# Expert lists made by one scatter and one read back, x fetches that pass over empty places, and the expert bias added by VectorE

**Profile.** One profiled execution on the slowest core, in us unless ns is written; L12 is line 12 of the kernel. 1 busy time (PEld: TensorE's weight loads), 2 busy tenths in 40 slices (PEclk: granted clock), 3 DMA queues, 4 the chain that ended last, 5 costly groups with the idle time before them and its releaser, 6 DMA issues. The chain is left out here.

```text
span 2659.7 us, 55822 instructions
## 1 busy us (share of the span) xinstructions
PE 2483.8 (93%) x24306; PEld 1570.6 (59%) x24306; DVE 1042.5 (39%) x1703; ACT 640.1 (24%) x1147; POOL 196.5 (7%) x174
## 2 busy tenths in 40 slices
PE   7989987999999999999999899789798799899998
PEld 6658855344444444444444478467677677788887
DVE  5575344322222222222222344557555434422233
ACT  4353331000000000000000232456454223422222
POOL 0002000100000000001100200001221000000000
PEclk9989998999999999999999899999999899899999
DMA  5344312999999999999999732521101223122220
GB/s 204 111 178 139 111 42 102 414 416 417 416 417 416 417 416 416 416 416 416 416 416 416 299 114 80 190 72 43 45 4 47 111 91 127 56 102 95 95 95 32
DMA packets 125173, 586.96 MB, mean 221 GB/s; under 512 B 15824, under 2 KB 29776, under 8 KB 80400
## 3 DMA queue, kind: packets, MB, share of 16 engines
q1 hardware_dynamic: 99952, 539.07, 51.1%
q10 hardware_dynamic: 18176, 24.98, 2.7%
q0 software_dynamic: 6912, 20.98, 2.1%
HBM read 564.00 MB, written 20.97 MB: 220 GB/s over the span
## 5 line engine op out<-in xcount | busy, mean ns | idle before, releaser
L1254 PE MATMUL psum<-weight_ring,expert_xT 128*32 128x512 f32 x3120 | 343.0, 596 | 6.8 <-DVE expert_xT L1337 6.8
L368 DVE TENSOR_TENSOR w_low<-weight_ring,w_high 128x2048 fp32r<-128x2048 f32 (+1 forms) x92 | 213.4, 2321 | 322.9 <-ACT w_high L363 322.5
L1254 PE MATMUL psum<-more_weights,expert_xT 128*32 128x512 f32 x3024 | 336.6, 593 | 2.4 <-DVE expert_xT L1337 2.4
L1301 ACT ACTIVATE sigmoid<-gate 128x768 f32<-128x768 f32 x32 | 27.0, 843 | 991.3 <-DVE gate L1343 991.3
L1254 PEld LDWEIGHTS psum<-weight_ring,expert_xT 128*32 128x32 f32 x3120 | 102.0, 111 | 240.4 <-issue 238.9
L363 ACT CAST w_high<-weight_ring 128x2048 fp32r<-128x2048 f32 (+1 forms) x88 | 166.6, 1893 | 289.4 <-PE psum L402 144.4
L1254 PEld LDWEIGHTS psum<-more_weights,expert_xT 128*32 128x32 f32 x3024 | 95.4, 110 | 198.0 <-issue 191.9
L1343 DVE TENSOR_SCALAR gate<-psum 128x768 f32<-128x768 f32 x32 | 30.7, 958 | 451.8 <-PE psum L1260 451.8
L1274 PE MATMUL psum<-more_weights,expert_hT 128*32 128x256 f32 x3168 | 176.8, 379 | 1.5 <-DVE expert_hT L1361 1.5
L1216 POOL DMA_INDIRECT expert_x<-hidden,index x96 | 98.3, 1024 | 1060.0 <-DVE index L1326 855.6
L1274 PE MATMUL psum<-weight_ring,expert_hT 128*32 128x256 f32 x2976 | 166.3, 379 | 0.0
(11 more groups left out here) (537 smaller groups left out, 3910.9 us busy)
## 6 DMA issues: line engine op xcount, KB each, us to landing
weight_ring<-in_w_gu SPq DMA_DIRECT2D x130, 1024.0 KB, 17.4
more_weights<-in_w_gu SPq DMA_DIRECT2D x126, 1024.0 KB, 17.7
more_weights<-in_w_down SPq DMA_DIRECT2D x66, 1024.0 KB, 18.9
weight_ring<-in_w_down SPq DMA_DIRECT2D x62, 1024.0 KB, 18.2
weight_ring<-in_w_in SPq DMA_DIRECT2D x35, 1024.0 KB, 5.8
weight_ring<-in_w_ada SPq DMA_DIRECT2D x24, 1024.0 KB, 4.9
weight_ring<-in_w_ffn_in SPq DMA_DIRECT2D x22, 1024.0 KB, 4.8
expert_table<-expert_y ACTq DMA_DIRECT2D x128, 96.0 KB, 7.0
```

The costliest lines, as they stand in the source:

```text
L368: self.m.nc.vector.tensor_tensor(low, w, high.bitcast(F32), ALU.subtract).then_inc(self.ready.sem, 1)
L1254: ins = T.matmul(ps[j][part(q), :], xT[:, j, k, :], w[:, :, q, :], start=(k == 0), stop=False)
L1301: nc.scalar.activation(s[:, :, :], g[:, :, :], ACT.Sigmoid, scale=1.702).then_inc(sig_done.sem, 1)
```

**Timings so far.**

- time, median of 3 runs: 2670.55 us (2666.36 to 2670.84)
- the profiled execution: its own time: 2661.5 us
- the profiled execution: span, first to last instruction: 2659.7 us
- busy time of TensorE: 2483.8 us, 93% of the span
- busy time of VectorE, ScalarE, GpSimd: 1042.5, 640.1 and 196.5 us
- bytes moved by DMA: 586.96 MB, mean 221 GB/s
- mean granted TensorE clock: 0.973 of full speed

**Reference program.**

```python
logits = xt @ w_router + b_router                    # 512 tokens, 32 experts
top_val, top_idx = lax.top_k(logits, 4)              # every token goes to 4 experts
gates = jax.nn.softmax(top_val, axis=-1)
...
def expert_block(args):                              # for every expert, on its tokens
    tok, g, e = args
    xb = xt[tok]                                     # rows of 1024 floats
    hb = clamped_swiglu(xb @ w_gu[e] + b_gu[e])      # 1024 -> 2048 -> 1024
    yb = hb @ w_down[e] + b_down[e]
    return yb * g[:, None]
```

**Change tried.** The lists of all the experts are made once, in DRAM, in the tensor `expert_lists` of 32 x 96 places with two floats each (4 x token, gate).

- In `project_and_route`, GpSimd, which had nothing to do in that block, writes a filling pair into all 3072 places: the first float is at least 2048, beyond the last row of `hidden` seen as 2048 quarter rows.
- `Slots.make` also computes for each pair of token and expert its row in the lists. POOL scatters the 2048 pairs by 16 indirect DMAs of 128 pairs of 8 bytes. They stand in POOL's order behind the fetches of experts 0 and 1 and ahead of that of expert 2.
- ScalarE waits for all the scatters behind the sigmoid of expert 0 and reads the lists back by four DMAs, one for each quarter of the partitions, into `list_held`. The lists lie by place in DRAM and the partition is the place within its group, so each run of the read is one pair, 8 bytes.
- VectorE waits for that read in expert 1, behind `swiglu(1)` and ahead of `copy_y(0)` and `turn_h(1)`, and makes all the indices `rows_at` in one instruction. From expert 3 on, POOL fetches by these, with a bound that skips the empty places, as soon as the transposes of the expert before are done. For experts 0 to 2 the lists are still made one by one.
- The bias: TensorE makes it once for each expert, in 4 matmuls into bank ps7, in the middle of the gate-and-up units (k == 4). ScalarE copies it to `bias_rows`, and VectorE adds it while it empties the banks, then clamps in place: four instructions where there were two.

```diff
+            pool.wait_ge(index_ready.sem, index_ready.at(1))
+            gather()
+            pool.wait_ge(lists_made.sem, lists_made.at(1))
+            for t in range(NT):
+                for k in range(TOPK):
+                    nc.gpsimd.indirect_dma_start(listing, bass.IndirectOffsetOnAxis(ap=late.rows[:, t, k:k + 1], axis=0), late.pairs[:, t, k, :], None,
+                                                 bounds_check=E * CAP - 1, oob_is_err=False).then_inc(scattered.sem, 16)
+            pool.wait_ge(index_ready.sem, index_ready.at(2))
+            gather()
+            pool.wait_ge(lists_ready.sem, lists_ready.at(1))
+            for e in range(3, E):
+                pool.wait_ge(x_ready.sem, x_ready.at(NR * e))
+                for j in range(NR):
+                    nc.gpsimd.indirect_dma_start(x[:, j, :], None, hidden, bass.IndirectOffsetOnAxis(ap=rows_at[:, NR * e + j:NR * e + j + 1], axis=0),
+                                                 bounds_check=NQ * S - 1, oob_is_err=False).then_inc(gathered[j].sem, 16)
...
-                    if k == GUN - 1:
+                    if k == 4:
                         pe.wait_ge(sel_ready.sem, e + sel_ready.at(1))
+                        for q in range(NQ):
+                            ins = T.matmul(ps[7][part(q), :], sel[:, :], by_quarters(bias[:, :])[:, :, q, :], start=True, stop=True)
+                        ins.then_inc(bias_done.sem, 1)
...
-                    if k == GUN - 1:
-                        for j in range(NR):
-                            for q in range(NQ):
-                                ins = T.matmul(ps[j][part(q), :], sel[:, :], by_quarters(bias[:, :])[:, :, q, :], start=False, stop=True)
-                        ins.then_inc(gu_done.sem, 1)
+                ins.then_inc(gu_done.sem, 1)
...
-                gate_up(GUN, e, e, lambda: make_list(e))
+                gate_up(GUN, e, e)
...
             def sigmoid(e):
+                act.wait_ge(bias_done.sem, e + bias_done.at(1))
+                nc.scalar.copy(shares[:, :], ps[7][:, :]).then_inc(bias_copied.sem, 1)
...
             sigmoid(0)
+            act.wait_ge(scattered.sem, scattered.at(16 * NT * TOPK))
+            for q in range(NQ):
+                act.dma_start(held[part(q), :, :], listing.rearrange("(n i) w -> i n w", i=ROUND)).then_inc(lists_held.sem, 16)
...
+                dve.wait_ge(bias_copied.sem, e + bias_copied.at(1))
                 dve.wait_ge(gu_done.sem, e + gu_done.at(1))
-                V.tensor_scalar(g[:, :, :], gate_up_banks[:, :, 0:QD], 7.0, None, ALU.min).then_inc(gate_ready.sem, 1)
-                V.tensor_scalar(u[:, :, :], gate_up_banks[:, :, QD:2 * QD], 7.0, -7.0, ALU.min, ALU.max).then_inc(gu_freed.sem, 1)
+                share = lambda i: shares[:, i * QD:(i + 1) * QD].unsqueeze(1).to_broadcast([P, NR, QD])
+                V.tensor_tensor(g[:, :, :], gate_up_banks[:, :, 0:QD], share(0), ALU.add).then_inc(gate_step.sem, 1)
+                V.tensor_tensor(u[:, :, :], gate_up_banks[:, :, QD:2 * QD], share(1), ALU.add).then_inc(gu_freed.sem, 1)
+                dve.wait_ge(gate_step.sem, e + gate_step.at(1))
+                V.tensor_scalar(g[:, :, :], g[:, :, :], 7.0, None, ALU.min).then_inc(gate_ready.sem, 1)
+                dve.wait_ge(gu_freed.sem, e + gu_freed.at(1))
+                V.tensor_scalar(u[:, :, :], u[:, :, :], 7.0, -7.0, ALU.min, ALU.max).then_inc(up_step.sem, 1)
...
-            with dve.Fori(1, LAST) as e:
-                next_index(e)
-                marks(bass.ds(e + 2, 1))
+            next_index(1)
+            leave_banks(1)
+            turn_x(2)
+            mark(slice(2, 3))
+            swiglu(1)
+            dve.wait_ge(lists_held.sem, lists_held.at(16 * NQ))
+            V.tensor_scalar(rows_at[:, :], held[:, :, 0], quarter[:, :], None, ALU.add).then_inc(lists_ready.sem, 1)
+            copy_y(0)
+            turn_h(1)
+            with dve.Fori(2, LAST) as e:
...
+        @block.gpsimd
+        def _(pool):
+            Q = nc.gpsimd
+            Q.memset(pads[:, :, 1], 0.0)
+            pool.wait_ge(loaded.sem, loaded.at(LOADS))
+            Q.tensor_scalar(pads[:, :, 0], tokf[0:ROUND, 0:1].to_broadcast([ROUND, E * NR]), float(NQ), float(NQ * S), ALU.mult, ALU.add
+                            ).then_inc(pad_made.sem, 1)
+            pool.wait_ge(pad_made.sem, pad_made.at(1))
+            pool.dma_start(listing.rearrange("(n i) w -> i n w", i=ROUND), pads[:, :, :]).then_inc(lists_filled.sem, 16)
+            pool.wait_ge(lists_filled.sem, lists_filled.at(16))
```

More of the change, by code:

```diff
@@ L1146, in list_rows, with experts @@
     return last
-def experts(m, st, lists, members, late, bias, eye, table, hidden):
+def experts(m, st, lists, members, late, bias, eye, table, hidden, listing):
     nc, ps, ring = m.nc, m.ps, m.ring
@@ L1157, in experts @@
     sel = sb("sel_gu", [96, ROUND], BF16)
-    ix, oc, iota, tok, lf, quarter = lists
+    ix, oc, iota, tok, lf, quarter, _ = lists
+    held, rows_at = sb("list_held", [P, E * NR, 2]), sb("list_index", [P, E * NR], I32)
+    shares = sb("bias_rows", [P, 512])
     part = lambda q: slice(ROUND * q, ROUND * q + ROUND)
@@ L1368, in _ @@
             marks(slice(2, 3))
-            late(dve)
+            late.make(dve, lists_made)
             leave_banks(0)
@@ L3344, with __init__ @@
 class Slots:
-    def __init__(self, m, place, idf, oh, rank, tot, gates, slots, flag, dense):
+    def __init__(self, m, place, tokf, idf, oh, rank, tot, gates, slots, flag, dense):
         self.m, self.tables, self.dense = m, (idf, oh, rank, tot, gates, slots, flag), dense
@@ L3352, in __init__, with make @@
         self.sf, self.so, self.of = place(0, "slots_f", [NT, TOPK]), place(0.125, "slots_pair", [2, NT, TOPK]), place(0.375, "over", [1])
+        self.tokf, self.pairs, self.rows, self.past = tokf, place(0.5, "list_pairs", [NT, TOPK, 2]), place(0.75, "list_rows", [NT, TOPK], I32), \
+            place(0.875, "list_past", [2, NT, TOPK])
         self.step, = stage_signals(m, "small_step")
-    def make(self, dve):
+    def make(self, dve, made):
         V, (idf, oh, rank, tot, gates, slots, flag), sf, so, of = self.m.nc.vector, self.tables, self.sf, self.so, self.of
@@ L3369, in make @@
         step_(V.tensor_reduce(sf[:, :, :], oh[:, :, :, :], AX.X, ALU.add))
+        past, pairs = self.past, self.pairs
+        tokens = self.tokf[:, :].rearrange("p (t n) -> p t n", n=2)
+        step_(V.tensor_reduce(past[:, 0, :, 0:1].rearrange("p t k -> p (t k)"), tokens, AX.X, ALU.add))
+        V.tensor_scalar(pairs[:, :, :, 0], past[:, 0, :, 0:1].to_broadcast([P, NT, TOPK]), float(NQ), None, ALU.mult).then_inc(self.step.sem, 1)
+        V.tensor_copy(pairs[:, :, :, 1], gates[:, 0, :, :]).then_inc(self.step.sem, 1)
+        V.tensor_scalar(past[:, 1, :, :], sf[:, :, :], float(CAP), float(2 * E * CAP), ALU.is_ge, ALU.mult).then_inc(self.step.sem, 1)
+        n[0] += 3
+        dve.wait_ge(self.step.sem, self.step.at(n[0]))
+        step_(V.scalar_tensor_tensor(past[:, 0, :, :], idf[:, :, 0:TOPK], float(CAP), sf[:, :, :], ALU.mult, ALU.add))
+        V.tensor_tensor(self.rows[:, :, :], past[:, 0, :, :], past[:, 1, :, :], ALU.add).then_inc(made.sem, 1)
         V.tensor_scalar(flag, of[:, :], float(CAP), None, ALU.is_gt).then_inc(self.step.sem, 1)
@@ L3381, in make, with project_and_route @@
         self.step.end(n[0])
-def project_and_route(m, o, split, place, top, hidden):
+def project_and_route(m, o, split, place, top, hidden, listing):
     nc, ps = m.nc, m.ps
@@ L3793, in program @@
                     cross_attention(m, st3, q, kT, vm, x, split)
-                lists, ranked = project_and_route(m, x, split, place, (eye, gates, members), hidden)
+                listing = nc.dram_tensor("expert_lists", (E * CAP, 2), F32).ap()
+                lists, ranked = project_and_route(m, x, split, place, (eye, gates, members), hidden, listing)
                 dense = place(8, "dense_gates", [NT, E])
-                late = Slots(m, place, *ranked, gates, slots, flag[:, :], dense).make
+                late = Slots(m, place, lists[-1], *ranked, gates, slots, flag[:, :], dense)
         if upto < 4: return finish(m)
@@ L3802, in program @@
             with ExitStack() as st2:
-                experts(m, st2, lists, members, late, bias, eye[0:96, :], table, hidden)
+                experts(m, st2, lists, members, late, bias, eye[0:96, :], table, hidden, listing)
             x = mix_place.pair(0, "mix_hT", KD)
```

26 lines of the change are left out of this document (14 added, 12 removed).

**Estimate beforehand.** TensorE was taken as the bound, the DMA engines 11 us behind. 31.5 + 2.2 + 1.6 - 28.3 = +7.0 us on the profiled 2661.5 gave 2668.5; with the runs' median 9.05 us higher, 2677.5, range 2657 to 2696.

**After the run.** Change in run time: +0.43%.

The changed kernel takes 2680.85 us, the median of 9 runs, against 2664.56 us for the kernel before beside it. The ratio on record is 1.0043, with a 95% interval of 1.0026 to 1.006, that is 11.5 us (7 to 16) more; the two medians alone lie 16.3 us apart, so the size is known to some us only. One run of 3668 us is left out as disturbed. The profiled execution took 2681.45 us, with a span of 2679.7 and a mean granted clock of 0.961. The forecast was 2677.5 in a range of 2657 to 2696, and slower was the likeliest sign.

A forecast was written before the change was run, and what follows sets the result against it.

The forecast's parts named there:

- TensorE's saving: In the experts, no list calls (0.49 us a turn) and 4 bias matmuls for 12 (0.44 us): together 28.3 us.
- The stop: TensorE stands still ahead of expert 1's down product, from about 537 to 568.6, for the lists' read: 31.5 us.
- VectorE waits for this read: In expert 1 VectorE waits for the lists ahead of `copy_y(0)` and `turn_h(1)`, holding up TensorE's down product at 537.1.
- the draining: Once TensorE stops, weights already issued drain in 17.5 us, while 76 more pairs per engine are read.
- The pair's price: A pair of the lists read alone costs 17.4 ns; the 526 left on each engine take 9.2 us.
- The clock: Behind the stop TensorE's clock has to rise again: +2.2 us.
- The start: At expert 1, where TensorE already waits for transposes, VectorE's added instructions in `leave_banks` aren't hidden: +1.6 us.
- TensorE stays the bound: After the stop, about 24 us in hand; TensorE needs 31.2 us an expert, DMA engines 31.8, losing 18 us in 29 experts.
- (a): Rival, chance 0.28: the lists' read is in by about 530, TensorE never stops, DMA engines become the bound: -7 us, 2663.5.
- (b): Rival, chance 0.14: pairs of the lists' read are dear, 41 ns alone or more: +20 us, 2690.
- (c): Rival, chance 0.05: GpSimd's filling, at four times a fetch's price a row, holds the routing back: +35 us more.
- (d): Rival without its own chance: skipping empty places in fetches saves nothing; no effect on the forecast, but takes (a)'s gain.

The follow-up runs named there:

- experiment 7: Changed kernel with ScalarE's read of the lists issued behind the sigmoid of expert 1, not expert 0: 2679.07 us, ratio 1.0023.
- experiment 1: Changed kernel with the lists ordered in DRAM so that each partition reads 768 contiguous bytes: 2662.28 us, ratio 0.9989.
- experiment 3: The kernel of experiment 1 with the third group's places filled from last to first, spreading the empty places: 2660.43 us, ratio 0.9977.
- experiment 4: Changed kernel with the same short-run loads of the lists issued by GpSimd in place of ScalarE: 2674.7 us, ratio 1.003.
- experiment 9: Kernel before with a pause of VectorE copies ahead of the last copy of outputs: seven copies 2673.24 us, ratio 1.0013; three 2665.19 us, ratio 0.9985.
- experiment 2: Kernel before with the bias part of the change alone, without the lists: 2661.4 us, ratio 0.9977.
- experiment 6: Changed kernel with filling pairs that name existing rows, so empty places are fetched too: 2681.04 us, measured one time.

**Why the prediction came out as it did.**

**TensorE's saving** was right: 0.49 + 0.44 = 0.93 us for a turn, measured 32.13 - 31.18 = 0.95.

**The stop.** The mechanism was right: 12288 runs, one for each weight packet while weights are queued, a TensorE that stops, weights that drain, and a rest that is read alone. The step that failed is "VectorE waits for this read": ScalarE was held in its own issue, which the prediction had costed as four issues in 2 us, so the bias copy of expert 1 was late and the stop began at 518.8, not at 537. That moved the stop and hardly its length (experiment 7). The length was 24.0 us, not 31.5. Experiment 7 has the stop at the prediction's own place, 25.3 us long, and shows which terms were too large. DMA queues there in 548 to 556, in 556 to 562 and in 562 to 568:

```profile
q1 hardware_dynamic: 441, 3.21, 98.9%
q10 hardware_dynamic: 441, 0.00, 3.5%
...
q1 hardware_dynamic: 253, 1.79, 78.3%
q10 hardware_dynamic: 2224, 0.02, 32.0%
...
q10 hardware_dynamic: 7625, 0.06, 77.9%
q1 hardware_dynamic: 5, 0.02, 1.1%
```

TensorE stops at 545.2. Weights keep the engines full for 14.0 us more, to 559.2; the prediction had 17.5, since it took the landing of one load for the draining. The other 600 or so pairs of each engine take 9.0 us, to 568.2, with the last weights among them, for 1.3 + 9.2. The index instruction begins 0.8 us later, at 568.98, for the 2 us to completion, which no row had given, and from there TensorE is 1.5 us away, as forecast. So of the 6.2 us between 31.5 and 25.3 the draining holds 3.5, the read 1.5 and its completion 1.2. The pair's price was too high by a quarter or so (13.5 ns of elapsed time in the changed kernel, 17.4 in the sum), but more pairs were left than the 526 of the sum, so little came of it. In the changed kernel the 24.0 us are 13.0 of draining, 7.0 until ScalarE is free at 538.8, and 4.0 for its copy and VectorE's way to the first transpose.

**The clock** behind the stop cost 12.98 - 10.47 = 2.5 us for 2.2. **The start** cost 3.64 - 2.39 = 1.25 us of waiting, and 1.7 us more since the 48 calls behind it ran partly at half clock (7.05 against 5.36): 2.9 for 1.6. That the clock drops in a wait lengthened by 1.25 us wasn't in the sum. The clamps in SBUF took 0.55 us each (0.81 once, in expert 0), below the 0.94 allowed.

**After the stop** the step "TensorE stays the bound" failed at the very end. Of the 24 us in hand there were some 20 at 600 (a load is issued 11 units of 31.18 / 12 us ahead, 28.6 us, and lands 8.8 us later), and the loss for each expert was 0.75 us, not 0.6 (landing times from 8.8 to 28.4 us over 26 experts). So the hand was empty three experts before the end: 2.5 us in the last turns. The turn of the DMA engines with places skipped was 31.9 us (experiments 1, 3 and 4) where the sum had 31.8, and skipping was worth 0.1 to 0.3 us, for 0.31. The exit then came 3.1 us later behind the late store, which no step had.

The sum for the experts is then 24.0 + 2.5 + 2.9 + 2.5 + 3.1, less the savings: with the 28.3 of the forecast 6.7; measured 6.0 and 6.5. The forecast's 7.0 came close by luck: the stop was 7.5 us shorter, and three things that the forecast had low or left out are 1.3 + 2.5 + 3.1 us. The level of 2677.5 was lucky a second time: it starts from 2670.55 us, and beside the changed kernel the kernel before took 2664.56, while the difference came out larger than forecast.

**The rest.** The timed runs differ by 11.5 us (7 to 16). Of it some 6.3 is shown in the experts. The other 5 (0.7 to 9.7) lies outside them, by the profiles in the recurrence above all (380.5 and 381.0 us before, 386.9 and 387.0 after, counted as in experiment 9). That surplus isn't the change's alone: the same stretch took 383.7 us or more in the profile of every edited kernel, the paused ones too, and time at half clock doesn't explain it, since experiment 4 had 385.8 us with 37 of them at half clock. In the timed runs, though, experiments 1, 3 and 4, which have the lists, are also 9, 7 and 7 us slower than their stage of the experts accounts for, while the bias alone (experiment 2) and experiment 7, which has the lists too, show 1 us each, all with intervals of some 3 us either way. Which of it is the change's, and how, stays open.

**The rivals.** (a) didn't come since ScalarE's queue gives each short run a turn of its own; from GpSimd's queue it comes, and is worth less than was worked out. (b), which needed some 40 ns, is refuted by 13.5. (c): the filling was issued at 396.86 and the block wasn't held up, with "ahead" at 457.6 and 456.6. (d) is refuted by experiment 6, by one execution.

**What to carry to other kernels.**

Count the contiguous runs of a small transfer, not its bytes: 98 KB in 12288 runs cost a stretch of 1040 us some 18, because each run took a turn beside a weight packet and TensorE had to stop until the read was through. Which engine's work stood behind the read hardly mattered (experiment 7). Put the partition outermost in a DRAM table that will be read back. And where two resources stand 11 us apart, a saving on the first lasts only until the second is the bound: of 28 us, some 12 were left in the stage (experiments 1 and 3), and 3 to 6 in the timed runs.

**What the runs showed that was not expected.**

- An engine that issues loads of many short runs is held in the issue: 0.34 us for the first of four loads of 3072 runs, 31.3 us for the longest, 40 us together beside weights (49 us in experiment 7); GpSimd issued the same four in 5.4 us.
- Runs of 8 bytes from DRAM keep an engine busy for about 9 ns each when nothing else is queued (8.9 to 9.8 in three kernels).
- Skipped places leave the fetch's packets as they were (144 for an expert on q0) and take bytes and time away: 0.27 MB and 2.4% of the engines on the mean of 26 experts, for 0.39 MB and 3.3%.
- The code ahead of the experts, the same but for the filling, took 452.6 to 465.1 us, and the code behind them, the same throughout, 1162.1 to 1181.4 us in the thirteen profiles. One profile of each kernel can't place a difference of 0.3%.
